# A mixture-of-experts router fed with unscaled rows block by block, and seat lists made by one-hot products

## The diff under test

The rows are no longer scaled before the router. TensorE turns `res` itself: the first half of the columns before the projection's last unit, the second half block by block between that unit's products, with the router's products in between. The norm's gain goes into the router's weights (`n2c`) and the row's factor is applied to the logits and, in the experts, to gate and up product (`slot_scale`). GpSimd multiplies the rows with the gain and stores them block by block to `token_rows`. The seat of a pair is compared with 0 to 127 to a one-hot matrix (`at_seat`), and eight matmuls sum token, pair and factor into each seat, so that `slots` comes from PSUM and the first two gathers start then. The table in memory remains for seats over 64 alone; it is filled and read after those gathers.

```diff
+            def turn_first(c):
+                if c == 0:
+                    pe.wait_ge(res1_ready, TB)
+                for b in range(TB):
+                    mm = nc.tensor.transpose(bank[c][:, b * P:b * P + P], res[:, b, c * P:c * P + P], ident)
+                mm.then_inc(turned, 1)
+            def turn_block(b):
+                pe.wait_ge(res1_ready, TB + b + 1)
+                for c in range(4):
+                    mm = nc.tensor.transpose(bank[4 + b][:, c * P:c * P + P], res[:, b, (4 + c) * P:(5 + c) * P], ident)
+                mm.then_inc(turned, 1)
+            def logits_first():
+                pe.wait_ge(narrow_hi, 2)
+                pe.wait_ge(narrow_lo, 2)
+                pe.wait_ge(u_hi_ready, KC + 4)
+                pe.wait_ge(u_lo_ready, KC + 4)
+                for b in range(TB):
+                    t = slice(b * P, b * P + P)
+                    for k in range(4):
+                        product(bank[b][0:36, 0:P], wr_hi[:, k], wr_lo[:, k], u_hi[:, k, t], u_lo[:, k, t], k == 0, False)
+            def logits_block(b):
+                pe.wait_ge(u_hi_ready, KC + 4 + b + 1)
+                pe.wait_ge(u_lo_ready, KC + 4 + b + 1)
+                t = slice(b * P, b * P + P)
+                for k in range(4, KC):
+                    mm = product(bank[b][0:36, 0:P], wr_hi[:, k], wr_lo[:, k], u_hi[:, k, t], u_lo[:, k, t], False,
+                                 k == KC - 1)
+                mm.then_inc(logits_ready, 1)
+            def turn_logits(b):
+                pe.wait_ge(logits_copied, b + 1)
+                nc.tensor.transpose(bank[b][:, P:P + 36], logit_t[0:36, b * P:b * P + P], ident[0:36, 0:36]) \
+                    .then_inc(logits_turned, 1)
...
+                    if n == U_MOE - 1:
+                        for c in range(4):
+                            turn_first(c)
...
-                    mm.then_inc(unit_used, 1)
...
+                        if b == TB - 1:
+                            mm.then_inc(unit_used, 1)
+                        elif n == U_MOE - 1:
+                            mm.then_inc(out_done, 1)
+                            if b == 1:
+                                logits_first()
+                                turn_block(0)
+                            if b == 2:
+                                turn_block(1)
+                                logits_block(0)
+            turn_block(2)
+            logits_block(1)
+            turn_block(3)
+            turn_logits(0)
+            turn_logits(1)
+            logits_block(2)
+            logits_block(3)
+            turn_logits(2)
+            turn_logits(3)
+            lanes = cols(con, C_COLS, "lane").unsqueeze(1).to_broadcast([P, TB, NE])
+            nc.tensor.matmul(bank[5][:, 0:TB * NE].rearrange("p (b e) -> p b e", b=TB), ident, lanes, start=True, stop=False)
             pe.wait_ge(owns_ready, 1)
             everyone = both[:].rearrange("p b e -> p (b e)")
-            nc.tensor.matmul(bank[5][:, 0:TB * NE], cols(con, C_COLS, "strict"), everyone, start=True, stop=True)
-            nc.tensor.matmul(bank[5][:, TB * NE:2 * TB * NE], ones, everyone, start=True, stop=True).then_inc(before_ready, 1)
+            for b in range(1, TB):
+                nc.tensor.matmul(bank[5][:, b * NE:TB * NE], ones, everyone[:, 0:(TB - b) * NE], start=False, stop=False)
+            nc.tensor.matmul(bank[5][:, 0:TB * NE], cols(con, C_COLS, "strict"), everyone, start=False, stop=True) \
+                .then_inc(before_ready, 1)
+            for b in range(TB):
+                mm = nc.tensor.matmul(bank[4][:, 0:NE], ones, both[:, b], start=b == 0, stop=b == TB - 1)
+            mm.then_inc(before_ready, 1)
+            for n in range(2 * TB):
+                if n % TB == 0:
+                    pe.wait_ge(seats_ready, SEATS_READY + n // TB + 1)
+                mm = nc.tensor.matmul(bank[7][:, 0:3 * NPAIR], at_seat[:, n], of_pair[:, n].rearrange("p c g -> p (c g)"),
+                                      start=n == 0, stop=n == 2 * TB - 1)
+            mm.then_inc(seats_summed, 1)
...
+            def row_half_square(half, b):
+                act.wait_ge(res1_ready, TB * half + b + 1)
+                n = TB * half + b
+                if n >= 2:
+                    act.wait_ge(sq_ready, 2 * TB + n - 1)
+                nc.scalar.activation(square_out[n % 2][:], res[:, b, half * 512:half * 512 + 512], ACT.Square,
+                                     accum_out=rms2[:, half, b:b + 1]).then_inc(sq_ready, 1)
+            def turned_hi(b):
+                act.wait_ge(turned, KC + 4 + b + 1)
+                nc.scalar.activation(u_hi[:, 4:8, b * P:b * P + P], bank[4 + b][:].rearrange("p (c t) -> p c t", c=4), ACT.Copy) \
+                    .then_inc(u_hi_ready, 1)
+            def copy_logits(b):
+                act.wait_ge(logits_ready, b + 1)
+                nc.scalar.activation(logit_t[0:36, b * P:b * P + P], bank[b][0:36, 0:P], ACT.Copy) \
+                    .then_inc(logits_copied, 1)
             for b in range(TB):
...
+                row_half_square(0, b)
+            act.wait_ge(wr_scaled, WR_SCALED + 1)
...
+            for b in range(TB):
+                turned_hi(b)
+                row_half_square(1, b)
+                if b:
+                    copy_logits(b - 1)
+            act.wait_ge(rms_arg, 3)
+            nc.scalar.activation(rms2[:, 2], rms2[:, 0], ACT.Sqrt, scale=1.0 / D, bias=eps).then_inc(root_ready, 1)
+            copy_logits(TB - 1)
...
+            def add_block(half, b):
+                if half == 0 or b == TB - 1:
+                    dve.wait_ge(unit_used, U_OUT + 2 * half + 2)
+                else:
+                    dve.wait_ge(out_done, OUT_DONE + b + 1)
+                c = slice(half * 512, half * 512 + 512)
+                nc.vector.tensor_tensor(res[:, b, c], bank[4 * half + b][:], res[:, b, c], ALU.add).then_inc(res1_ready, 1)
+            def turned_lo(b):
+                dve.wait_ge(u_hi_ready, KC + 4 + b + 1)
+                t = slice(b * P, b * P + P)
+                nc.vector.tensor_tensor(u_lo[:, 4:8, t], bank[4 + b][:].rearrange("p (c t) -> p c t", c=4),
+                                        u_hi[:, 4:8, t].bitcast(F32), ALU.subtract).then_inc(u_lo_ready, 1)
+            split(U_OUT + 1)
+            split(U_OUT + 2)
+            for b in range(TB):
+                add_block(0, b)
+            split(U_OUT + 3)
+            dve.wait_ge(params_landed, 16)
+            w_r = cols(par2, P2_COLS, "w_r").rearrange("p (k c) -> p k c", k=KC)
+            nc.vector.tensor_tensor(w_r, w_r, cols(par2, P2_COLS, "n2c").unsqueeze(2).to_broadcast([P, KC, 36]), ALU.mult) \
+                .then_inc(wr_scaled, 1)
+            chain(nc.vector.tensor_copy(pairs[:, :, :, 0:2], cols(par2, P2_COLS, "pairs").rearrange("p (b k c) -> p b k c", b=TB, k=2)))
+            chain(nc.vector.tensor_copy(seat_of[:, :, :, 0:2], cols(par2, P2_COLS, "seat_of").rearrange("p (k b c) -> p k b c", b=TB, k=2)))
+            dve.wait_ge(narrow_hi, 2)
+            nc.vector.tensor_tensor(wr_lo[:], w_r, wr_hi[:].bitcast(F32), ALU.subtract).then_inc(narrow_lo, 1)
+            for c in range(4):
+                dve.wait_ge(u_hi_ready, KC + c + 1)
+                nc.vector.tensor_tensor(u_lo[:, c], bank[c][:], u_hi[:, c].bitcast(F32), ALU.subtract).then_inc(u_lo_ready, 1)
+            add_block(1, 0)
+            add_block(1, 1)
+            turned_lo(0)
+            add_block(1, 2)
+            turned_lo(1)
+            add_block(1, 3)
+            turned_lo(2)
+            turned_lo(3)
+            dve.wait_ge(sq_ready, 4 * TB)
+            nc.vector.tensor_tensor(rms2[:, 0], rms2[:, 0], rms2[:, 1], ALU.add).then_inc(rms_arg, 1)
             dve.wait_ge(root_ready, 3)
             chain(nc.vector.reciprocal(rms2[:, 3], rms2[:, 2]))
...
...
+            for k in range(2):
+                last = nc.vector.tensor_copy(seat_of[:, k, :, 2], rms2[:, 3])
+            chain(last)
+            by_pair = owns[:].rearrange("p k b (g l) -> p (k b) g l", l=2)
+            chain(nc.vector.tensor_tensor(in_pair[:], by_pair[:, :, :, 0], by_pair[:, :, :, 1], ALU.add))
+            nc.vector.tensor_tensor(of_pair[:], in_pair[:].unsqueeze(2).to_broadcast([P, 2 * TB, 3, NPAIR]),
+                                    seat_of[:].rearrange("p k b c -> p (k b) c").unsqueeze(3)
+                                    .to_broadcast([P, 2 * TB, 3, NPAIR]), ALU.mult)
+            dve.wait_ge(before_ready, 1)
+            seats = bank[5][:, 0:TB * NE].rearrange("p (b e) -> p b e", b=TB)
+            limit = cols(con, C_COLS, "limit").unsqueeze(1).to_broadcast([P, TB, NE])
+            chain(nc.vector.tensor_tensor(over[:], seats, limit, ALU.is_ge))
+            chain(nc.vector.scalar_tensor_tensor(row[:], over[:], NO_SEAT, seats, ALU.mult, ALU.add))
+            chain(nc.vector.tensor_tensor(owned[:], owns[:], row[:].unsqueeze(1).to_broadcast([P, 2, TB, NE]), ALU.mult))
```

(125 more changed lines are left out.)

67 lines of the change are left out of this document (19 added, 48 removed).

## The program it belongs to

```python
h = h + hybrid_mixer(rms_norm(h, norm1_g[l]), ...)          # ends in y @ w_out
h = h + hierarchical_moe(rms_norm(h, norm2_g[l]), ...)

def rms_norm(x, g):
    y = xf * lax.rsqrt(jnp.mean(xf * xf, axis=-1, keepdims=True) + EPS)
    return (y * g.astype(jnp.float32)).astype(x.dtype)

def hierarchical_moe(xn, w_rg, b_rg, w_re, b_re, w_gate, w_up, w_down):
    p_g = jax.nn.softmax(xf @ w_rg + b_rg, axis=-1)
    g_sel = jnp.argmax(p_g, axis=-1)                          # one of 4 groups
    le = (xf @ w_re + b_re).reshape(t, N_EXPERT_GROUPS, EXPERTS_PER_GROUP)
    le = jnp.take_along_axis(le, g_sel[:, None, None], axis=1)[:, 0]
    top_p, top_i = lax.top_k(jax.nn.softmax(le, axis=-1), TOP_K)
    ...
    def expert_block(args):                                   # for each expert's tokens
        hid = jax.nn.silu(xblk @ w_gate[e]) * (xblk @ w_up[e])
        return hid @ w_down[e]
    y = jax.ops.segment_sum(yb * row_w[:, None], row_tok, ...)
```

## The kernel as it stood

| what | value |
|---|---|
| time, median of 3 | 2305.22 us (2304.67 to 2305.83) |
| profiled execution, span | 2303.5 us |
| PE, DVE, ACT, POOL busy | 90%, 39%, 29%, 16% |
| chain that ended last, by engine | PE 65%, DMA 18%, DVE 7%, issue 5% |
| chain, `moe_w<-weights_in` (expert weights) | 17% |
| expert weights | 204 transfers of 1024 KB, 25.2 us to landing (median) |
| 230 to 275.6 us (projection) | PE busy 45.57 us, granted clock 0.96 |
| 317 to 338 us (seat table, gather) | PE busy 0.15 us, granted clock 0.50, DMA 23 GB/s |
| 420 to 830 us (expert rounds) | DMA share 1.02, 421 GB/s, PE busy 314.56 of 410 us |

### One profiled run, no edit

One profiled execution on the slowest core, in us unless ns is written; L12 is line 12 of the kernel. 1 busy time (PEld: TensorE's weight loads), 2 busy tenths in 40 slices (PEclk: granted clock), 3 DMA queues, 4 the chain that ended last, 5 costly groups with the idle time before them and its releaser, 6 DMA issues.

```text
span 2303.5 us, 25950 instructions
## 1 busy us (share of the span) xinstructions
PE 2073.0 (90%) x10252; PEld 1541.4 (67%) x10252; DVE 904.3 (39%) x1162; ACT 663.9 (29%) x840; POOL 362.9 (16%) x354
## 2 busy tenths in 40 slices
PE   6996839777777779999989999999999999999998
PEld 5895623322222238888867888877789977888887
DVE  5436230000000016667764333334775334433332
ACT  3434111000000005666643221223222333221222
POOL 0000020000000002545531100111434101100100
PEclk9998869999999999999989999999999999999999
DMA  5220439999999983111212222223222322222220
GB/s 204 83 101 3 156 120 395 422 422 421 421 421 421 421 362 129 73 55 59 90 43 92 92 91 92 92 97 115 82 91 94 128 74 91 92 95 103 93 93 37
DMA packets 57641, 378.10 MB, mean 164 GB/s; under 512 B 8945, under 2 KB 9041, under 8 KB 13905
## 3 DMA queue, kind: packets, MB, share of 16 engines
q1 hardware_dynamic: 51120, 363.02, 40.3%
q0 software_dynamic: 6432, 13.83, 1.7%
HBM read 370.99 MB, written 15.26 MB: 168 GB/s over the span
## 4 chain that ended last, share of the span: by engine, by line
PE 65%; DMA 18%; DVE 7%; issue 5%; ACT 3%; POOL 1%; SPq 0%; DVEq 0%; POOLq 0%; ACTq 0%
PE bank L557 19%; PE bank L558 18%; PE bank L559 18%; DMA moe_w<-weights_in 17%; PE bank L786 3%; PE bank L763 2%; DVE o_tmp L2196 1%; PE bank L860 1%; DVE k_dec L2172 1%; PE bank L1183 1%; PE bank L685 1%; POOL k_rot L2585 1%; PE bank L961 1%; PE bank L973 1%; DVE ws L2181 0%
## 5 line engine op out<-in xcount | busy, mean ns | idle before, releaser
L557 PE MATMUL bank<-u_hi,w_hi 128*128 128x512 f32 x1152 | 463.8, 403 | 0.7 <-issue 0.7
L558 PE MATMUL bank<-u_lo,w_hi 128*128 128x512 f32 x1152 | 455.9, 396 | 0.0
L559 PE MATMUL bank<-u_hi,w_lo 128*128 128x512 f32 x1152 | 455.6, 396 | 0.0
L1709 DVE TENSOR_TENSOR w_lo<-raw,w_hi 128x2048 fp32r<-128x2048 f32 x96 | 233.0, 2427 | 300.2 <-ACT w_hi L1234 299.9
L763 PE MATMUL bank<-moe_w,xe 128*64 128x512 f32 x1088 | 261.1, 628 | 89.8 <-DMA moe_w<-weights_in 88.6
L763 PEld LDWEIGHTS bank<-moe_w,xe 128*64 128x64 f32 x1088 | 91.1, 144 | 258.9 <-issue 258.7
L1234 ACT ACTIVATE w_hi<-raw 128x2048 fp32r<-128x2048 f32 x96 | 183.6, 1913 | 273.5 <-PE bank L559 272.6
L557 PEld LDWEIGHTS bank<-u_hi,w_hi 128*128 128x128 f32 x1152 | 216.9, 188 | 54.0 <-issue 3.5
L558 PEld LDWEIGHTS bank<-u_lo,w_hi 128*128 128x128 f32 x1152 | 216.8, 188 | 52.5 <-issue 2.4
L559 PEld LDWEIGHTS bank<-u_hi,w_lo 128*128 128x128 f32 x1152 | 216.5, 188 | 52.6
L557 PE MATMUL bank<-w_hi,u_hi 128*128 128x256 f32 (+1 forms) x640 | 191.9, 300 | 7.3 <-issue 7.3
(11 more groups left out here) (415 smaller groups left out, 2744.8 us busy)
## 6 DMA issues: line engine op xcount, KB each, us to landing
moe_w<-weights_in SPq DMA_DIRECT2D x204, 1024.0 KB, 25.2
raw<-weights_in SPq DMA_DIRECT2D x128, 1024.0 KB, 4.8
y_pairs<-pair_rows SPq DMA_DIRECT2D x4, 1024.0 KB, 7.9
res<-x_in SPq DMA_DIRECT2D x1, 2048.0 KB, 8.1
token_rows<-xn POOLq DMA_DIRECT2D x1, 2048.0 KB, 7.0
v_rows<-vals SPq DMA_DIRECT2D x2, 1024.0 KB, 6.0
vals<-v_rows SPq DMA_DIRECT2D x2, 1024.0 KB, 6.9
out<-out_tile SPq DMA_DIRECT2D x4, 512.0 KB, 2.6
```

The lines of the kernel that those rows point to most:

```text
L557: nc.tensor.matmul(out_ap, a_hi, b_hi, start=first, stop=False)
L558: nc.tensor.matmul(out_ap, a_hi, b_lo, start=False, stop=False)
L559: return nc.tensor.matmul(out_ap, a_lo, b_hi, start=False, stop=last)
L1709: nc.vector.tensor_tensor(w_lo[:, n % 2], raw[:, n % RAW], w_hi[:, n % 2].bitcast(F32), ALU.subtract) \
```

## On the chip

Change in run time: -1.1%.

| | before | changed |
|---|---|---|
| time, median of 4 | 2305.52 us (2304.67 to 2307.71) | 2282.51 us (2277.69 to 2285.11) |
| ratio | | 0.9893, 95% interval 0.9879 to 0.9907 |

A forecast was written before the change was run, and what follows sets the result against it. It took the serial path to the experts' first product, then the expert weight stream (DMA share 1.02), as the bound. Gains of 10 and 16 us summed to 26 us, 2279 us; it predicted 2280 us, range 2271 to 2291.

The forecast's parts named there:

- The path is serial and the end follows the first product nearly one for one: Last projection residual add to experts' first product, 65.3 us: an earlier first product moves weight stream and end nearly equally.
- The router's half gains 10 us: Last residual add to logits, 26.1 us before: transposes, squares and most router products move earlier, gaining about 10 us.
- the length behind the last residual add: Router work remaining between the projection's last residual add and the logits: about 8 us.
- The delay of the projection's end: Projection's last unit: 28 transposes and 60 short products put before or between its products delay its end by 8 us.
- The short products: Router products of 128 columns on TensorE: each should cost less than half the 0.23 us step of 512 columns.
- Why that half gains: Add to logits: transposes, squares and most router products go before or between the projection's last unit's products; about 10 us.
- The second half gains 16 us: `both` to first expert product, 33.9 us before: about 18 by the one-hot route, `slots` after about 6; gain about 16.
- VectorE's later work, not the gather, holds the first product: Before the first expert product: VectorE copies turned rows after table, share and bound work, near 17 us; gather route 14.
- The table's scatters run under the first round: The table's eight scatters in memory were to run during the first expert round.
- The strongest way to the other side: Router and first rounds: short products and waits cost as much as long, late table work delays gathers; slower 0.03.
- The end named for it, 2312 us: Whole kernel: if dear short products and late gathers gave back all 26 us, it would end at 2312 us.

## Afterwards

### Why the prediction was right, and which of its terms were off

The main cause. The expert rounds are bound by the stream of expert weights (421 GB/s, DMA share 1.02 from 420 to 830 us), and that stream starts when TensorE has used its first buffer, 6.5 us after the first expert product, before and after the change. The change brings the first product 28.3 us nearer: from the residual add of the projection's first half it took 87.7 us before and takes 59.4 us now. The whole program became 23.0 us faster, and 25.3 us when both kernels were timed again in one session. What was moved confirms it: with the first two gathers put back behind the table in memory the first product came 19.2 us later and only 7.8 us of the gain over the kernel before were left; with the router put back as it was, 15.0 us later and 8.5 us left.

Point by point:

1. *The path is serial and the end follows the first product nearly one for one.* Right. Over the changed kernel and its four variants the first product gained 28.4, 9.2, 13.4, 25.0 and 31.1 us, and the time 23.0, 7.8, 8.5, 21.0 and 27.7 us: 1.4 to 5.4 us less each time, and the order is the same, though 7.8 and 8.5 us are too near each other to be told apart (the changed kernel's second timing, 28.3 and 25.3 us, fits in).

2. *The router's half gains 10 us.* Too low: it gains 15 us. Counted from that first residual add, the logits were complete after 48.8 us (302.0 - 253.2) before and after 33.6 us now. Two terms were mis-sized. The larger miss is the length behind the last residual add, put at 8 us: it is 4.9 us (282.68 to 287.6). The delay of the projection's end, put at 8 us, is 6.2 us (from the first half's add to the add behind the projection's last product it took 22.4 us before, 28.6 us now), from 24 transposes (the prediction's count of 28 was a slip) and 60 short products. The short products were the unknown; the PE timeline of the changed kernel shows them (the second column is the modelled time of one, the step is the difference of the starts):

```profile
272.39 0.22 PE L578 MATMUL bank<-u_hi,wr_hi 128*36 128x128 f32 x1
272.44 0.22 PE L579 MATMUL bank<-u_lo,wr_hi 128*36 128x128 f32 x1
272.50 0.22 PE L580 MATMUL bank<-u_hi,wr_lo 128*36 128x128 f32 x1
```

One steps by 0.06 us, a quarter of the 0.23 us of a product of 512 columns, so cutting the router's product into blocks of tokens cost nothing per column.

3. *Why that half gains* was put down to the work moved before or between the projection's products. Mostly it is something else. With all of TensorE's router work put behind the projection, but on unscaled rows, the first product came only 3.3 us later. The rest, some 12 of 15 us, comes mainly from taking the scaling of the rows off the path. With scaled rows the chain held four squares of 1.2 us in a row, the root, and four multiplies of 4.88 us together, before the first transpose could start, as lines of the chain of the kernel before show:

```profile
276.33 1.16 ACT y_rows L1337 x2
...
280.06 1.16 ACT y_rows L1337 x2
...
281.89 4.88 DVE xn L1922 x4
286.82 4.54 PE bank L725 x20
```

That is 10.5 us (276.33 to 286.82). The other 1.4 us or so, and what the work in blocks of tokens adds to it, were not separated.

4. *The second half gains 16 us.* It gained 13.2 us (33.9 us from `both`, the matrix of each token's two experts, to the first product before, 20.7 now). `slots`, the list of tokens by seat, came 8.5 us after `both`, not 6: counting the tokens ahead and summing the seats on TensorE took 1.49 + 0.60 and 3.66 us of that. TensorE ran them slowly: after the logits it had little to do, and the granted clock was 0.57 from 290 to 302 us and 0.50, the lower level of 1.2 GHz, from 302 to 317 us. The same eight transposes of gathered rows took 1.97 us from 307.76 us, at that lower level, and 1.09 us from 330.01 us, where the granted clock was 1.00. So the estimate was 2.5 us short here; how much of that is the clock was not separated.

5. *VectorE's later work, not the gather, holds the first product.* Right, and it is what the change leaves on the table: the PE timeline of the changed kernel has the turn of the gathered rows done by 309.7 us, and VectorE copied them at 312.35, with no idle time before.

```profile
307.76 1.97 PE L825 MATMUL bank<-con,x_rows 128*128 128x128 f32 x8 [6.63 <-DMA x_rows<-token_rows,slots]
```

    With 4 us of that work put behind the copy, the first product came 2.7 us earlier. Then the gather is what it waits for; in that kernel it took 5.19 us, against 3.94 us in the kernel before, where nothing else moved: it now runs while the last of the first round's weights land (in that kernel 418 GB/s from 304 to 306 us, 412 from 306 to 308). The Trainium skill, "DMA: Bandwidth & Descriptors", section "Anatomy of one DMA — SWDGE (gpsimd) path", gives about 2.0 us and the bytes at 436 GB/s for a DMA issued by GpSimd; by that figure a gather of 512 KB is an estimated 3.2 us. The traces lie 0.7 us above it alone and 2 us above it beside the weights.

6. *The table's scatters run under the first round.* Right: they ran from 309.25 to 319.9 us, and the first gather that comes after them was issued at 342.32 us, behind the rows of round 0. The strongest way to the other side, short products as dear as long ones and late gathers, did not come: a short product steps by 0.06 us, and no gather stands on the changed kernel's chain between the first expert product and the last. The end named for it, 2312 us, did not follow from its own words either: a kernel that gives back all 26 us ends at 2305.

Too low by 5 us in one half and too high by 3 us in the other, the terms made a sum of 26 us where 28.3 us was there. The time was then 2.5 us above the forecast because 3.0 to 5.4 us (by the medians) were given back. The path was right; that the misses in its terms and what was given back nearly cancel is luck. In the two profiles of one session some 2.5 us were: 1.7 us in the weight stream (from the first refill to the last copy of expert rows 511.8 us instead of 510.1), 0.9 us ahead of the change and 0.7 us behind the experts, less 0.8 us between the last of those copies and the reset of the next layer's state. The stream's loss is there in all four kernels that gather before the table is filled (511.5 to 512.1 us) and not in the one that gathers after it (510.6 us); what in it is at work was not tried.

### What to carry to other kernels

When a stage is bound by a stream that starts on the consumer's first use, measure the serial stretch from the last fixed event to that first use, and take everything off it: the end follows nearly one for one. Look there for a scaling that commutes with the next product (here the norm's factor, applied to 36 logits instead of 1024 columns) before fitting work into another engine's gaps: here the first was worth some 10 to 12 us to the first product, the second about 3. A list that goes through memory puts scatters, read-back and their landings in a row: from the end of `both` to the landed rows 30.3 us passed (307.4 to 337.7), with the one-hot product 14.7 us (293.0 to 307.7); what then ends last is whatever an engine was given to do for later.

### What the runs showed of the hardware that was not expected

The same products of 512 columns step by 0.2333 us in both executions of the kernel before (11.20 us for a chunk's 48) and by 0.2343 us in all six of the changed kernel and its variants (11.25 us). It costs some 2 us over the 44 chunks of the feed-forward layers. The granted clock reads 1.00 in both. The changed kernel's table of constants is 32 columns longer, so that the tiles behind it lie 128 bytes further on; whether that is the cause was not tried.
